# Expert result rows stored in sixteen pieces of 8 partitions instead of four pieces of 32

## The chip, the core and the metric

The kernel runs on one core of one Trainium2 chip. The core has a matrix engine (PE, with its weight loads PEld), a vector engine (DVE), a scalar engine (ACT), GpSimd (POOL) and SyncE (SP), which here does nothing but issue transfers. All transfers of the core run on the same 16 DMA engines. The metric is the device time of one execution in microseconds; a comparison takes the median of several runs.

## The reference

Two pre-norm encoder layers work on 256 tokens of width 1024 in float32. Each has a gated mixer of three attention branches and then a feed-forward part: a dense SwiGLU in layer 0, and eight SwiGLU experts of which each token uses two in layer 1. The change lies in the experts:

```
def swiglu(h, w_gu, w_down):
    g, u = jnp.split(h @ w_gu, 2, axis=-1)
    return (jax.nn.silu(g) * u) @ w_down

def moe_swiglu(h, w_router, w_gu, w_down):
    logits = (ht @ w_router)
    top_val, top_idx = lax.top_k(logits, 2)
    top_w = jax.nn.softmax(top_val, axis=-1)
    ...
    for e in range(8):
        out = out + gates[:, e:e+1] * swiglu(ht, w_gu[e], w_down[e])
```

`w_gu[e]` is 1024 x 7168 and `w_down[e]` is 3584 x 1024, so that one expert's weights are 44.0 MB and the eight of them 352 MB, read once.

## The kernel before, in words

**Layers.** Attention and the dense feed-forward run first, with weight tiles of up to 1 MB (128 partitions x 2048 floats) in a ring of six slots. After the router, the experts are sorted by the number of their tokens and worked on in that order, positions 0 to 7. Position `p` has room for `CAPS[p]` tokens, (96, 64, 64, 96, 96, 96, 96, 64), which the code counts in groups of 32: `GROUPS` is (3, 2, 2, 3, 3, 3, 3, 2). GpSimd scatters the normalised token rows to `picked_rows` in DRAM, one stretch of 96 rows for each position.

**One expert on PE.** `up` (L1763 to L1787) multiplies 32 tiles of `w_gu`, and `down` (L1789 to L1810) 16 tiles of `w_down`. Each weight tile is cut into four column streams, and stream `s` uses PE's rows of output 32s to 32s+31, so that the result of one expert lies in PSUM as 128 partitions = 4 streams x 32 tokens, with 256 columns of the 1024 for each group. Before each tile PE waits for that tile's load: all 16 counts of the slot's semaphore (`moe_tile`, L1468 to L1472). After it, PE raises `w_used`.

**Loads.** SP issues all weight loads in one order into a ring of 16 slots, and before each it waits until PE has used the tile that lay in that slot 16 tiles ago. For position `p` it runs `load_rest(p)` (tiles 16 to 47 of that expert, and among them `load_picked`, the token rows of the next one), then `load_first(p)` (tiles 0 to 15 of the next expert), and then it waits for the copies of the result and issues the stores of position `p` (L658 to L662). The next thing in SP's queue is `load_rest(p + 1)`. Which weights to load is read from `who`.

**Results.** For positions 0 to 6, ACT and DVE copy the result from PSUM to `y_raw` (L1046, L1048, L1441), after waiting for the stores of the position before (L1036, L1439). The stores write `y_raw` to `y_rows` in DRAM: for stream `s`, 32 partitions with `GROUPS[p]` pieces of 1 KB each. When the stores of positions 0 to 6 have landed (L817), GpSimd gathers the two result rows of each token from `y_rows` (L818 to L820), and DVE adds them to `x` (`add_came`, L1401 to L1407). The result of position 7 never goes to DRAM: PE adds its rows by a one-hot product. The overflow rounds behind this are not entered with these inputs.

**Counts.** Every transfer raises its semaphore by 16 in all. `y_stored` begins with `Y_ZEROED` = 48 from three transfers of zeroes, and each position added 16 x `STREAMS` = 64. SP's own transfers, loads and stores, go out on one hardware queue, q1.

Of the kernel before, what the change touches and what calls it, by code (L numbers as in the profile page):

```python
# [42 lines left out]
EXPERTS, EXPERT_DIM = 8, 3584  # L43
# [20 lines left out]
TOKENS = 32  # L64
TOKEN_GROUPS = SLOTS // TOKENS
GROUPS = [cap // TOKENS for cap in CAPS]
SMALL = [p for p in range(EXPERTS) if CAPS[p] < SLOTS]
UNWRITTEN = [p for p in SMALL if p < EXPERTS - 1]
Y_ZEROED = 16 * (1 + len(UNWRITTEN))
STREAMS = 4  # L70
PARTS = 2
Y_STREAM = D_MODEL // STREAMS
STREAM = (COLS, EXPERT_DIM // STREAMS - COLS)
# [124 lines left out]
def build(nc, x_in, norm_gains, w_in, qk_gains, na_rpb, w_branch, w_out, ffn_w_gu, ffn_w_down,  # L198
# [15 lines left out]
    with ExitStack() as ctx:  # L214
# [119 lines left out]
        at = [TOKEN_GROUPS * STREAM[0]]  # L334
# [68 lines left out]
        y_copied, y_stored, came_ready = sem("y_copied"), sem("y_stored"), sem("came_ready")  # L403
# [167 lines left out]
        def _(sp):  # L571
# [72 lines left out]
            def load_round(first_item, first):  # L644
                if not first:
                    with sp.Fori(0, EXPERTS - 1) as e:
                        load_rest(first_item + e, e)
                        load_first(first_item + e, e + 1)
                expert = EXPERTS - 1
                if first:  # L650
                    expert = 0
                    for p in range(EXPERTS - 1):
                        load_rest(p, expert, True)
                        sp.wait_ge(who_ready, 1)
                        expert = sp.value_load(who[0:1, p + 1:p + 2], min_val=0, max_val=EXPERTS - 1)
                        load_first(p, expert)
                        sp.wait_ge(y_copied, p * 2 + 4)
                        rows = by_expert(y_rows)[p][0:CAPS[p], :].rearrange("(b p) n -> p b n", p=TOKENS)  # L658
                        for s in range(STREAMS):
                            ys = y_raw[s * TOKENS:(s + 1) * TOKENS, 0:GROUPS[p] * Y_STREAM]  # L660
                            sp.dma_start(rows[:, :, s * Y_STREAM:(s + 1) * Y_STREAM],  # L661
                                         ys.rearrange("p (b n) -> p b n", b=GROUPS[p])).then_inc(y_stored, 16)  # L662
                load_rest(first_item + (EXPERTS - 1), expert)

# [25 lines left out]
        def _(pool):  # L691
# [122 lines left out]
                                                 h[:, b, :], None).then_inc(dispatched, 16)  # L814

            pool.wait_ge(picked_done, 2 * EXPERTS)
            pool.wait_ge(y_stored, Y_ZEROED + 16 * STREAMS * (EXPERTS - 1))  # L817
            for i in range(2 * BLOCKS):  # L818
                nc.gpsimd.indirect_dma_start(came[i], None, y_rows,
                                             bass.IndirectOffsetOnAxis(ap=came_i[:, i:i + 1], axis=0)).then_inc(came_ready, 16)  # L820
# [3 lines left out]
        def _(act):  # L824
# [103 lines left out]
            for layer in range(DEPTH):  # L928
# [58 lines left out]
                if layer % 2 == 0:  # L987
                    for s in range(FFN_STEPS):
                        gate_tile = used(layer // 2, "g", s)
                        split.dense(gate_tile + 2)  # L990
                        if layer == 0 and 2 <= s < 5:
                            n = NO_ROW // (3 * P)
# [32 lines left out]
            def expert(item, e, more, first):  # L1025
                groups = GROUPS[e] if first else TOKEN_GROUPS
                order = y_order(groups)
                for part in range(PARTS):
                    act.wait_ge(w_used, moe_used(item, MOE_PLACE[("g", part, DC - 1)]))
                    for b in range(groups):  # L1030
                        nc.scalar.activation(act_cols(b, part), bank[b][:, 0:STREAM[part]], ACT.Silu).then_inc(silu_done, 1)  # L1031
                if more:
                    act.wait_ge(w_used, moe_used(item, MOE_PLACE[("u", PARTS - 1, DC - 1)]))
                    picked_out(item + 1, CAPS[e + 1] if first else SLOTS)
                if first:
                    act.wait_ge(y_stored, item * 16 * STREAMS + Y_ZEROED)  # L1036
                for b in order:
                    cols = slice(b * Y_STREAM, (b + 1) * Y_STREAM)
                    if b == order[0]:
                        act.wait_ge(last_y_done, item + 1)  # L1040
                    if b == order[1]:
                        act.wait_ge(w_used, moe_used(item, MOE_TILES - 1))
                    if not (first and more):
                        nc.scalar.copy(y_hi[:, cols], y_place(b)).then_inc(y_hi_ready, 1)
                    elif b == order[0]:
                        nc.scalar.copy(y_raw[:, cols], y_place(b)).then_inc(last_y_copied, 1)  # L1046
                    elif b == order[1]:
                        nc.scalar.copy(y_raw[:, cols], y_place(b)).then_inc(y_copied, TOKEN_GROUPS + 1 - groups)  # L1048
# [5 lines left out]
        def _(dve):  # L1054
# [320 lines left out]
            def expert(item, e, more, first):  # L1375
                groups = GROUPS[e] if first else TOKEN_GROUPS

                def act_product(part):
                    dve.wait_ge(w_used, moe_used(item, MOE_PLACE[("u", part, DC - 1)]))
                    for b in range(groups):  # L1380
                        dve.wait_ge(silu_done, units(item, first) + (part * groups + b + 1))
                        v = act_cols(b, part)
                        nc.vector.tensor_tensor(v, v, bank[3 + b][:, 0:STREAM[part]], ALU.mult).then_inc(act_ready, 1)  # L1383

                def act_out(part):

                    for b in range(groups):
                        dve.wait_ge(act_ready, units(item, first) + (part * groups + b + 1))
                        nc.vector.transpose(actT[part][:, b], act_cols(b, part).rearrange("p (t c) -> p c t", t=TOKENS))\
                            .then_inc(actT_ready, 1)  # L1390

                def add_rows(b):

                    dve.wait_ge(scattered, (on_chip(item) - 1) * BLOCKS + (b + 1))
                    for s in range(STREAMS):
                        v = x[:, b, s * Y_STREAM:(s + 1) * Y_STREAM]
                        nc.vector.scalar_tensor_tensor(out=v, in0=bank[SCATTER_BANKS[b][s]][:, 0:Y_STREAM],
                                                       scalar=gate_now[:, b:b + 1], in1=v,
                                                       op0=ALU.mult, op1=ALU.add).then_inc(banks_read, 1)

                def add_came(i):  # L1401
                    k, b = divmod(i, BLOCKS)
                    dve.wait_ge(came_ready, 16 * 2 * BLOCKS)
                    nc.vector.scalar_tensor_tensor(out=x[:, b, :], in0=came[i], scalar=(w0, w1)[k][:, b:b + 1], in1=x[:, b, :],
                                                   op0=ALU.mult, op1=ALU.add).then_inc(dve_step, 1)
                    steps[0] += 1
                    dve.wait_ge(dve_step, steps[0])  # L1407

                scatters = not (first and more)
                if scatters:  # L1410
                    if first:
                        choose_tokens(last_two[:, 0])
                    else:
                        dve.wait_ge(banks_read, (on_chip(item) - 1) * BLOCKS * STREAMS)
                    nc.vector.tensor_copy(gate_now, last_two[:, 1] if first else gate_x[:, e, :]).then_inc(gate_now_ready, 1)
                    dve.wait_ge(gate_now_ready, on_chip(item))
                    dve.wait_ge(placeT_done, on_chip(item))
                    last = nc.vector.tensor_copy(placeT[:, 0:2 * SEQ], bank[3][:, :])
                    if groups == TOKEN_GROUPS:
                        last = nc.vector.tensor_copy(placeT[:, 2 * SEQ:], bank[4][:, 0:SEQ])  # L1420
                    last.then_inc(placeT_ready, 1)
                    if more:
                        choose_tokens(rank_x[:, e + 1, :])
                for part in range(PARTS):
                    act_product(part)
                    act_out(part)
                if first and not more:
                    for i in range(2 * BLOCKS):
                        add_came(i)
                if scatters:  # L1430
                    for n, b in enumerate(y_order(groups)):
                        cols = slice(b * Y_STREAM, (b + 1) * Y_STREAM)
                        dve.wait_ge(y_hi_ready, y_units(item, first) + (n + 1))
                        nc.vector.tensor_tensor(y_lo[:, cols], y_place(b), y_hi[:, cols], ALU.subtract).then_inc(y_ready, 1)
                    for b in range(BLOCKS):
                        add_rows(b)
                elif groups == TOKEN_GROUPS:
                    dve.wait_ge(w_used, moe_used(item, MOE_TILES - 1))
                    dve.wait_ge(y_stored, item * 16 * STREAMS + Y_ZEROED)  # L1439
                    b = y_order(groups)[2]  # L1440
                    nc.vector.tensor_copy(y_raw[:, b * Y_STREAM:(b + 1) * Y_STREAM], y_place(b)).then_inc(y_copied, 1)  # L1441

# [460 lines left out]
```

## Time and profile before

| what | value |
|---|---|
| three runs | 1496.57, 1497.49, 1500.15 us; median 1497.49 us |
| profiled execution | 1494.15 us, span 1492.4 us, granted clock 0.993 |
| PE busy | 1388.7 us (93% of the span) |
| DVE, ACT, POOL busy | 477.2, 344.8, 102.5 us |
| read from and written to DRAM | 462.38 MB and 9.57 MB |
| chain that ended last | PE 70%, SP's queue 17%, DMA 6%, DVE 4% |

The experts take the stretch from about 629 us to 1480 us. The profile's slices show a DMA rate of 400 to 420 GB/s in nearly all of it, and the granted PE clock at full speed. A busy PE is not a PE at its peak there: one PE instruction of the experts holds a quarter of the array, and four overlap.

### The profile page before, as it was taken

Reading aid. Unit: us, or ns where it says so; the run is one execution under the profiler, and the core shown is the slowest. Engines: PE = TensorE matmul, PEld = TensorE weight load, DVE = VectorE, ACT = ScalarE, POOL = GpSimd, SP = SyncE. Lnnn points to the kernel's source line nnn. Section 1 sums busy time; section 2 is a strip of 40 time slices with the busy share of each in tenths; the row PEclk is TensorE's granted clock in tenths of the full one; section 3 lists DMA queues with packets and bytes.
Section 4 is the critical chain, followed back from the end, with each engine's and each line's share of the span. In section 5 each row is a group of like instructions: output and inputs, shape, how many; then the busy total and the mean of one; then the engine's idle time right before and its main releaser. Section 6 shows DMA issues by size and latency. Waiting matters only on the chain.

```text
span 1492.4 us, 31419 instructions
## 1 busy us (share of the span) xinstructions
PE 1388.7 (93%) x14205; PEld 864.9 (58%) x14205; DVE 477.2 (32%) x697; ACT 344.8 (23%) x502; POOL 102.5 (7%) x128
## 2 busy tenths in 40 slices
PE   6999999999999999799997777999999999999765
PEld 4898889999878889535533113335345345345122
DVE  4775685555468668502000000010020020010021
ACT  4545753333454566200000000000000000000000
POOL 5502000010032000300000000000000000000100
PEclk9999999999999999899999999999999999999998
DMA  9645455655555427799999999999999999999995
GB/s 292 214 148 128 132 193 198 243 201 198 175 165 176 134 93 295 298 362 400 419 417 418 420 418 418 419 417 418 419 418 418 418 418 419 399 418 418 414 417 213
DMA packets 134938, 470.11 MB, mean 315 GB/s; under 512 B 10160, under 2 KB 66384, under 8 KB 106128
## 3 DMA queue, kind: packets, MB, share of 16 engines
q1 hardware_dynamic: 131248, 457.10, 78.6%
q0 software_dynamic: 2176, 6.29, 1.8%
q10 hardware_dynamic: 1376, 4.66, 0.8%
q8 instruction: 113, 1.85, 0.5%
q14 instruction: 25, 0.20, 0.0%
HBM read 462.38 MB, written 9.57 MB: 316 GB/s over the span
## 4 chain that ended last, share of the span: by engine, by line
PE 70%; SPq 17%; DMA 6%; DVE 4%; issue 1%; POOL 1%; ACT 1%; DVEq 0%; ACTq 0%; POOLq 0%
PE bank L1782 22%; PE bank L1804 12%; PE bank L1476 11%; PE bank L1477 10%; PE bank L1478 10%; SPq L616 9%; SPq L621 6%; DMA w_hi<-in_moe_w_down 2%; DMA w_slot<-in_moe_w_gu 1%; DMA w_slot<-in_w_in 1%; DMA w_slot<-in_moe_w_down 1%; SPq L661 1%; PE bank L1512 1%; PE bank L1541 1%; DVE w_slot_lo L515 1%
## 5 line engine op out<-in xcount | busy, mean ns | idle before, releaser
L1782 PE MATMUL bank<-w_slot,a 128*32 128x384 f32 (+1 forms) x4704 | 455.8, 540 | 34.5 <-DMA w_slot<-in_moe_w_gu 33.8
L1782 PEld LDWEIGHTS bank<-w_slot,a 128*32 128x32 f32 x4704 | 151.6, 110 | 333.9 <-issue 249.1
L515 DVE TENSOR_TENSOR w_slot_lo<-w_slot,w_hi_lo 128x2048 fp32r<-128x2048 f32 (+1 forms) x93 | 209.3, 2258 | 108.0 <-ACT w_hi_lo L508 107.2
L508 ACT CAST w_hi_lo<-w_slot 128x2048 fp32r<-128x2048 f32 (+1 forms) x93 | 174.0, 1877 | 126.5 <-PE bank L1478 113.3
L1383 DVE TENSOR_TENSOR a<-a,bank 128x512 f32<-128x512 f32 (+1 forms) x16 | 9.9, 620 | 585.4 <-PE bank L1782 585.4
L1804 PE MATMUL bank<-w_slot,b 128*32 128x256 f32 x2688 | 152.0, 380 | 13.3 <-DMA w_slot<-in_moe_w_down 13.3
L1476 PE MATMUL bank<-w_hi_lo,a_lo 128*128 128x512 f32 x312 | 123.3, 395 | 9.5 <-DVE a_lo L1077 4.7
L1804 PEld LDWEIGHTS bank<-w_slot,b 128*32 128x32 f32 x2688 | 85.6, 110 | 78.0 <-DMA w_slot<-in_moe_w_down 25.6
L1476 PE MATMUL bank<-b_lo,w_hi_lo 128*128 128x256 f32 x448 | 127.0, 283 | 0.8 <-DVE b_lo L1077 0.8
L1477 PE MATMUL bank<-b_lo,w_hi_lo 128*128 128x256 f32 x448 | 126.8, 283 | 0.0
L1478 PE MATMUL bank<-b_lo,w_slot_lo 128*128 128x256 f32 x448 | 126.8, 283 | 0.0
L1477 PE MATMUL bank<-w_slot_lo,a_lo 128*128 128x512 f32 x312 | 122.6, 393 | 0.0
L1478 PE MATMUL bank<-w_hi_lo,a_lo 128*128 128x512 f32 x312 | 122.3, 392 | 0.0
L1476 PE MATMUL bank<-a_lo,w_hi_lo 128*128 128x256 f32 x384 | 112.1, 292 | 1.3 <-DVE w_slot_lo L515 1.3
L1477 PE MATMUL bank<-a_lo,w_hi_lo 128*128 128x256 f32 x384 | 108.5, 283 | 0.0
L1478 PE MATMUL bank<-a_lo,w_slot_lo 128*128 128x256 f32 x384 | 108.4, 282 | 0.0
L1031 ACT ACTIVATE a<-bank 128x512 f32<-128x512 f32 (+1 forms) x16 | 8.7, 544 | 420.2 <-PE bank L1782 420.2
L1476 PEld LDWEIGHTS bank<-b_lo,w_hi_lo 128*128 128x128 f32 x448 | 85.9, 192 | 1.6 <-issue 1.1
L1477 PEld LDWEIGHTS bank<-b_lo,w_hi_lo 128*128 128x128 f32 x448 | 85.9, 192 | 0.5
L1478 PEld LDWEIGHTS bank<-b_lo,w_slot_lo 128*128 128x128 f32 x448 | 85.9, 192 | 0.0
L1804 PE MATMUL bank<-w_slot,a 128*32 128x256 f32 x1344 | 77.6, 384 | 7.8 <-DMA w_slot<-in_moe_w_down 7.6
L1476 PEld LDWEIGHTS bank<-a_lo,w_hi_lo 128*128 128x128 f32 x384 | 73.3, 191 | 11.2 <-issue 8.5
(196 smaller groups left out, 1241.1 us busy)
## 6 DMA issues: line engine op xcount, KB each, us to landing
w_slot<-in_moe_w_gu SPq DMA_DIRECT2D x112, 1024.0 KB, 26.1
w_slot<-in_moe_w_gu SPq DMA_DIRECT2D x112, 768.0 KB, 19.3
w_slot<-in_moe_w_down SPq DMA_DIRECT2D x80, 1024.0 KB, 23.8
w_slot<-in_w_in SPq DMA_DIRECT2D x44, 1024.0 KB, 5.1
w_slot<-in_ffn_w_gu SPq DMA_DIRECT2D x22, 1024.0 KB, 5.0
w_hi<-in_moe_w_gu SPq DMA_DIRECT2D x16, 1024.0 KB, 26.6
w_slot<-in_moe_w_down SPq DMA_DIRECT2D x32, 512.0 KB, 24.0
w_hi<-in_moe_w_down SPq DMA_DIRECT2D x16, 1024.0 KB, 22.7
```

The lines of the kernel that those rows point to most:

```text
L508: nc.scalar.copy(hi_slot[n % HI_RING][:, 0:WIDTH[n]], raw[:, 0:WIDTH[n]]).then_inc(hi_ready, 1)
L515: eng.tensor_tensor(lo, raw, hi, ALU.subtract).then_inc(lo_ready, 1)
L616: sp.dma_start(raw_slot[slot][:, 0:width], moe_w_gu[0, e][c * P:(c + 1) * P, col:col + width])\
L621: sp.dma_start(raw_slot[slot][:, 0:n * D_MODEL].rearrange("p (c n) -> p c n", c=n), rows.rearrange("(p c) n -> p c n", p=P)[:, first:first ...
L661: sp.dma_start(rows[:, :, s * Y_STREAM:(s + 1) * Y_STREAM], ys.rearrange("p (b n) -> p b n", b=GROUPS[p])).then_inc(y_stored, 16)
L1476: nc.tensor.matmul(place, lhs[0], rhs[0], start=first, stop=False)
L1477: nc.tensor.matmul(place, lhs[0], rhs[1], start=False, stop=False)
L1478: return nc.tensor.matmul(place, lhs[1], rhs[0], start=False, stop=last)
L1512: last = nc.tensor.matmul(score_bank(d, e)[:, b * SEQ:(b + 1) * SEQ], qkT[rows, qc, b * P:(b + 1) * P], qkT[rows, kc, :], start=True, stop ...
L1541: last = nc.tensor.matmul(pv_bank(v)[rows, 0:SEQ], v_sb[:, kc, vcol:vcol + HEAD], probT_of(v, g, e)[:, kc, :], start=g == 0 and kc == 0, s ...
L1782: last = nc.tensor.matmul(bank[first_bank + b][s * TOKENS:(s + 1) * TOKENS, 0:width], pickedT[:, c, b * TOKENS:(b + 1) * TOKENS], w[:, s * ...
L1804: last = nc.tensor.matmul(y_place(b)[s * TOKENS:(s + 1) * TOKENS, :], actT[part][:, b, first_chunk + n, :], w[:, col:col + Y_STREAM], star ...
```

## The change

The stores of one position are issued in pieces of `Y_PIECE` = 8 partitions in place of 32: four pieces for each stream, 16 transfers for each position instead of 4, each a quarter as large (24 KB or 16 KB instead of 96 KB or 64 KB). The rows written, their addresses and the runs of 1 KB are the same. The three waits on `y_stored` count 16 x 16 = 256 for each position instead of 64. Nothing else is changed.

```
+Y_PIECE = 8
+Y_STORES = STREAMS * TOKENS // Y_PIECE
...
                         for s in range(STREAMS):
-                            ys = y_raw[s * TOKENS:(s + 1) * TOKENS, 0:GROUPS[p] * Y_STREAM]
-                            sp.dma_start(rows[:, :, s * Y_STREAM:(s + 1) * Y_STREAM],
-                                         ys.rearrange("p (b n) -> p b n", b=GROUPS[p])).then_inc(y_stored, 16)
+                            for t in range(0, TOKENS, Y_PIECE):
+                                at = s * TOKENS + t
+                                ys = y_raw[at:at + Y_PIECE, 0:GROUPS[p] * Y_STREAM]
+                                sp.dma_start(rows[t:t + Y_PIECE, :, s * Y_STREAM:(s + 1) * Y_STREAM],
+                                             ys.rearrange("p (b n) -> p b n", b=GROUPS[p])).then_inc(y_stored, 16)
...
-            pool.wait_ge(y_stored, Y_ZEROED + 16 * STREAMS * (EXPERTS - 1))
+            pool.wait_ge(y_stored, Y_ZEROED + 16 * Y_STORES * (EXPERTS - 1))
...
-                    act.wait_ge(y_stored, item * 16 * STREAMS + Y_ZEROED)
+                    act.wait_ge(y_stored, item * 16 * Y_STORES + Y_ZEROED)
...
-                    dve.wait_ge(y_stored, item * 16 * STREAMS + Y_ZEROED)
+                    dve.wait_ge(y_stored, item * 16 * Y_STORES + Y_ZEROED)
```

## Rows read from the trace of the kernel before

**Rows 1.** Busy time by stretch: us, busy of each engine, clock, DMA share, GB/s.
```profile
core 0: us, PE busy (x) PEld busy (x) DVE busy (x) ACT busy (x) POOL busy (x), PEclk, DMA share, GB/s
781.00:932.00 151.00, 116.80 (x1500) 42.67 (x1492) 8.30 (x12) 4.58 (x11) 0.00 (x0) 1.00 1.02 419
932.00:1017.00 85.00, 83.70 (x967) 31.41 (x968) 8.48 (x12) 3.20 (x7) 0.00 (x0) 1.00 1.02 419
1017.00:1371.00 354.00, 354.00 (x4828) 157.75 (x4829) 26.65 (x39) 14.32 (x33) 0.00 (x0) 1.00 1.01 416
1371.00:1475.00 104.00, 77.75 (x909) 25.56 (x904) 12.19 (x16) 2.33 (x5) 3.81 (x4) 0.98 0.97 399
```

**Rows 2.** The chain that ended last, in order of time: start, us, what.
```profile
984.28 21.55 DMA w_slot<-in_moe_w_down
...
1017.25 26.04 PE bank L1804 x480
1043.29 72.16 PE bank L1782 x768
...
1126.62 26.04 PE bank L1804 x480
...
1452.64 26.30 DMA w_hi<-in_moe_w_down
```

**Rows 3.** PE in order of time near the end: start, us, idle before and its releaser.
```profile
1462.54 1.93 PE L1804 MATMUL bank<-w_slot,b 128*32 128x256 f32 x32 [0.56 <-DMA w_slot<-in_moe_w_down]
...
1469.12 1.07 PE L1804 MATMUL bank<-w_slot,a 128*32 128x256 f32 x16 [1.70 <-DMA w_slot<-in_moe_w_down]
1471.60 4.97 PE L1804 MATMUL bank<-w_slot,a 128*32 128x256 f32 x64 [1.40 <-DMA w_slot<-in_moe_w_down]
```

**Rows 4.** DMA queues between 1017 and 1126 us: packets, MB, share of 16 engines.
```profile
DMA packets 7626, 45.57 MB, mean 418 GB/s; under 512 B 862, under 2 KB 1246, under 8 KB 4026
...
q1 hardware_dynamic: 7612, 45.35, 100.8%
q8 instruction: 12, 0.20, 0.7%
```

**Rows 5.** DMA issues of the whole run: count, KB each, median us to landing.
```profile
w_slot<-in_moe_w_gu SPq DMA_DIRECT2D x112, 1024.0 KB, 26.1
...
w_slot<-in_w_in SPq DMA_DIRECT2D x44, 1024.0 KB, 5.1
...
y_rows<-y SPq DMA_DIRECT2D x20, 96.0 KB, 16.4
...
y_rows<-y SPq DMA_DIRECT2D x8, 64.0 KB, 20.2
...
late<-y_rows,came_i POOLq DMA_INDIRECT x1, 14.3
```

**Rows 6.** SP's issues in order of time: start, us, line, what, count.
```profile
739.45 2.50 SPq L661 DMA_DIRECT2D y_rows<-y  x4
742.13 12.71 SPq L616 DMA_DIRECT2D w_slot<-in_moe_w_gu  x9
...
1054.40 8.94 SPq L661 DMA_DIRECT2D y_rows<-y  x4
...
1268.97 10.61 SPq L661 DMA_DIRECT2D y_rows<-y  x4
```

**Rows 7.** Busy time by stretch ahead of and during the landing of position 3's stores.
```profile
1052.00:1062.00 10.00, 10.00 (x98) 3.00 (x94) 0.00 (x0) 0.00 (x0) 0.00 (x0) 1.00 1.02 423
...
1072.00:1082.00 10.00, 10.00 (x100) 2.99 (x92) 0.00 (x0) 0.00 (x0) 0.00 (x0) 1.00 1.02 417
```

**Rows 8.** The store line by itself (L661): issue to landing of its 28 transfers.
```profile
DMA to landing us min/median/max: 11.4/18.6/21.5
```

**Rows 9.** POOL and DVE in order of time: the gather and the first add.
```profile
1408.22 0.98 POOL L819 DMA_INDIRECT a<-y_rows,came_i  x1 [773.46 <-DMA y_rows<-y]
...
1446.72 1.24 DVE L1404 SCALAR_TENSOR_TENSOR x_sb<-a,pick,x_sb 128x1024 f32<-128x1024 f32 x1
```

## The prediction

> **What bounds the kernel now.** I read the busy times by stretch first, then the chain of waits, then the DMA views. In every stretch of the experts the DMA engines are full: a share of about 1 at 416 to 419 GB/s from 781 to 1371 us [rows 1]. What PE does beside it goes by the expert's size. In 781 to 932 us (positions 1 and 2, two groups) PE is busy for 116.80 of 151 us and idles for weights; in 1371 to 1475 us (position 7, two groups) for 77.75 of 104; in 1017 to 1371 us (three groups) it is never idle [rows 1]. The chain says the same: it runs through a load until 1005.83 (984.28 + 21.55), then through PE without a gap, and ends in the load of 1452.64 [rows 2].
>
> The two limits lie close together in the middle. From one chain row of down products to the next, PE takes 1126.62 - 1017.25 = 109.37 us for an expert of three groups [rows 2]. The DMA queues moved 45.57 MB in 109 us, all they can [rows 4]. So PE's freedom from waits between 1017 and 1371 us is no wide margin, and what the DMA engines lose or gain over the whole stretch is settled in the DMA-bound last expert: the last weights land when the DMA engines have moved everything ahead of them.
>
> PE waits for all sixteen counts of a load, so the slowest of the sixteen engines ends the wait. Near the end, loads make PE wait 0.56 us as a rule, and now and then 1.70 or 1.40 us [rows 3]. 
>
> **The change part by part.**
>
> *What is stored, and where it lies.* 20 stores of 96 KB and 8 of 64 KB are 2432 KB [rows 5], or 19 groups of 128 KB (positions 0 to 6). On sixteen engines that is 152 KB each; one engine moves 418 / 16 = 26.1 GB/s [rows 4]; so the stores hold each engine for 152 x 1024 / 26100 = 5.96 us, which is 0.94 us for each expert of three groups. That these small rows cost no more than their bytes is seen in the rate: 417 GB/s where the stores of position 3 land, 423 just ahead [rows 7].
>
> *What the pieces do.* A transfer is dealt to the engines by partitions. A piece of 32 can give each of sixteen engines two; a piece of 8 can occupy eight engines at most, and I take it that it is the same eight each time. Then eight engines carry 304 KB (11.92 us) and eight carry nothing: +5.96 us for one half, -5.96 us for the other. Stores and refills share these engines, so the sign hangs on whether the eight that store are the eight that refill.
>
> [...]
>
> *Which half.* No view gives a packet's engine. [...]
>
> *With different halves.* In one expert of three groups, the refill eight now carry 12.2 / 8 = 1.5 us of refills + 0.94 us of stores = 2.5 us beyond weights; afterwards 1.5. The other eight carry 0.94 now and 1.9 afterwards. So at the least the slowest engine gains 2.5 - 1.9 = 0.6 us for each such expert, over 19/3 of them 3.5 us; at the most 0.94 us, or 5.96 in all, as long as the early eight live on the lead they have. They have one, for they have run ahead since the first experts, and a refill seems to cost more than its own packet, so I take 5.5 us. PE doesn't eat the gain: between 1017 and 1371 us it can't go faster, but the last expert is DMA-bound, and there what the engines saved earlier comes back as weights that land earlier.
>
> *SP's side.* Twelve more issues for each position. Unhindered, four took 2.50 us, 0.6 each [rows 6], so 7.5 us more for SP before `load_rest` of the next position. Queued behind them are weight loads only. The cover is the queue: a load is issued 26.1 us (median) before it lands [rows 5]. Bounds: 0, while this cover stands, and 12 x 10.61 / 4 = 32 us an expert by the slowest issue seen [rows 6], where the cover would be gone. I take 0, since an issue as slow as that is SP waiting for room in the full queue, and pieces a quarter as large should need a quarter of the room.
>
> *The waits.* The three waits count more but wait for the same bytes. ACT and DVE need the stores of a position an expert later, about 109 us, against a landing after 21.5 us at most [rows 8]. GpSimd's gather starts at 1408.22, and its first use is at 1446.72 [rows 9]: 38 us apart, against 14.3 us from issue to landing for the gather's slowest transfer [rows 5] and the 7.5 us by which the stores may be issued later. Cost 0.
>
> *Sum.* -5.5 us: the profiled execution would go from 1494.15 to 1488.7 us. The runs' median lies 3.3 us above that execution, and I carry the difference over: 1497.49 - 5.5 = 1492.0 us.
>
> **The rivals.**
>
> *The same half.* The stores gather on refilling engines; if one of the refill engines is among the eight, it is enough, since the slowest one counts. [...] Price: 5.96 us, all of it, because the late engines are never idle in this stage: 1503.5. If eight neighbouring partitions also read slower together, by as much again, 1509.5.
>
> *All sixteen still share.* The pieces are dealt by rows and not by partitions, or successive pieces take turns among the halves. For: a piece has 24 or 16 rows of 1 KB, enough for sixteen engines. Against: nothing in the trace. Then nothing moves: 1497.5.
>
> *The queue counts transfers.* At 8.94 / 4 = 2.2 us from issue to issue [rows 6] and 26.1 us to landing [rows 5], about 12 transfers are in flight; if that is a number of places and not of bytes, sixteen pieces fill all of them with 288 KB, 0.7 us of work, and the engines run dry until a load comes through an empty queue, 5.1 us as in the dense stage [rows 5]. With four issues still to go at 0.6 us, less the 0.7: some 6 to 7 us an expert, of which PE's surplus hides little; over seven about +40 us: 1537. Against: four stores of under 100 KB among the twelve leave no dip in the rate now [rows 7].
>
> [...]
>
> **How the numbers follow.** A measurement here can tell about 0.3%, 4.5 us, from no change. Different halves: 0.50, of which 0.40 over 4.5 us and 0.10 under (3.5 is its lower end). The same half: 0.27, of which 0.26 is over 4.5 us. All sixteen: 0.15. Counted places: 0.08. So faster 0.40, the same 0.10 + 0.01 + 0.15 = 0.26, slower 0.26 + 0.08 = 0.34. The likeliest case alone gives 1490 to 1494.5. The range that leaves out two in ten goes from 1489.5 to 1506: outside lie the counted places, the doubled price of the same half, and a rest below.
>
> **What would show it.** In the changed profile: 112 store issues of 24 or 16 KB in the list of DMA issues; in 1017 to 1371 us still PE without a gap; in 1371 to 1475 us and in 781 to 932 us fewer waits of PE for loads, by 1 to 6 us in all. With the same half, those waits are longer by as much, and PE begins to wait in 1017 to 1371 us too. Slices below 400 GB/s behind the stores would show counted places. The forecast is wrong if the waits grow, and its mechanism is wrong if the time moves but PE's waits for loads don't.

## The result, and the profile after

| | before | after |
|---|---|---|
| median of four runs | 1497.03 us (1494.62 to 1500.15) | 1508.35 us (1507.31 to 1511.94) |
| profiled execution, its span | 1494.15 us, 1492.4 us | 1507.31 us, 1505.5 us |
| from PE's first expert tile to just ahead of its 10041st instruction from there, near the end of position 7 | 842.10 us | 853.62 us |

The ratio is 1.0072, with an interval of 1.0053 to 1.0092: 11.3 us slower. The forecast was 5.5 us faster, and the time lies above the range. Of the 13.1 us between the two spans, 3.0 lie ahead of the experts (PE's first expert tile starts at 632.46 us in place of 629.45), where nothing was changed; two single executions differ by as much. The stretch of the last row is 11.5 us longer, and what follows it 1.4 us shorter: the loss is in the expert stage.

The stretches of [rows 1], after:

```profile
core 0: us, PE busy (x) PEld busy (x) DVE busy (x) ACT busy (x) POOL busy (x), PEclk, DMA share, GB/s
781.00:932.00 151.00, 117.29 (x1444) 42.06 (x1440) 8.28 (x12) 4.21 (x10) 0.00 (x0) 0.98 1.02 417
932.00:1017.00 85.00, 81.30 (x916) 28.87 (x912) 7.36 (x11) 3.58 (x8) 0.00 (x0) 1.00 1.01 410
1017.00:1371.00 354.00, 352.05 (x4760) 155.02 (x4752) 27.83 (x41) 13.95 (x32) 0.00 (x0) 1.00 1.00 406
1371.00:1475.00 104.00, 78.25 (x960) 27.17 (x956) 12.20 (x16) 2.70 (x6) 3.80 (x4) 1.00 1.00 409
```

The DMA rate between 1017 and 1371 us has gone from 416 to 406 GB/s, and PE, which had no gap there, now idles for 354.00 - 352.05 = 1.95 us. The 10 GB/s are 3.5 MB in 354 us, or 8.5 us of moving at 416. The last stretch shows more, not less (409 in place of 399): its loads come later, so that more of them fall into it.

What PE waits for in the expert stage (us in total, times, longest), before:

```profile
PE bank L1782 <- DMA w_slot<-in_moe_w_gu: 33.8, 54, 1.7
PE bank L1804 <- DMA w_slot<-in_moe_w_down: 20.8, 31, 1.7
```

and after:

```profile
PE bank L1786 <- DMA w_slot<-in_moe_w_gu: 38.9, 57, 2.5
PE bank L1808 <- DMA w_slot<-in_moe_w_down: 22.8, 34, 2.1
```

Together 7.1 us more of waits, and the longest has grown from 1.7 to 2.5. That is where the loss shows. Of the 853.62 - 842.10 = 11.5 us, 5.3 stand as busy time (785.69 us for the same 10040 PE instructions, 9952 of them of the experts, that took 780.40), which the views don't take apart, and 6.2 as idle time (the other waits are 0.9 us less).

SP's issues around the stores of position 3, which [rows 6] show before, and the two issue rows that answer to the stores in [rows 5]:

```profile
1056.09 7.76 SPq L618 DMA_DIRECT2D w_hi<-in_moe_w_gu  x2
1063.89 18.27 SPq L665 DMA_DIRECT2D y_rows<-y  x16
1082.68 6.11 SPq L618 DMA_DIRECT2D w_slot<-in_moe_w_gu  x9
```

```profile
y_rows<-y SPq DMA_DIRECT2D x80, 24.0 KB
y_rows<-y SPq DMA_DIRECT2D x32, 16.0 KB
```

Sixteen stores hold SP for 18.27 us where four held it for 8.94. The rate around them, to be held against [rows 7]:

```profile
1064.00:1074.00 10.00, 10.00 (x100) 3.04 (x96) 0.00 (x0) 1.57 (x3) 0.00 (x0) 1.00 1.01 419
1074.00:1084.00 10.00, 10.00 (x96) 3.00 (x92) 0.00 (x0) 0.00 (x0) 0.00 (x0) 1.00 0.72 288
1084.00:1094.00 10.00, 10.00 (x104) 3.18 (x100) 1.08 (x2) 0.00 (x0) 0.00 (x0) 1.00 0.98 368
```

While the stores pass, the engines are busy for 0.72 of their time and move 288 GB/s in place of 417. Such dips follow the stores of six of the seven positions, as this row of the profile's page shows (40 slices of the span, before and then after; after, 403, 400, 372, 391, 381 and 393 from the 21st slice on):

```profile
GB/s 292 214 148 128 132 193 198 243 201 198 175 165 176 134 93 295 298 362 400 419 417 418 420 418 418 419 417 418 419 418 418 418 418 419 399 418 418 414 417 213
GB/s 284 202 156 131 131 194 196 245 198 194 187 151 177 129 94 309 299 364 404 419 403 418 416 416 419 400 417 418 372 418 418 391 420 417 381 419 418 393 418 254
```

Such dips were to show that the queue counts transfers. Which engines run dry has to be read from the sixteen landing marks of a load, which the views fold into one. The load issued at 1082.7 us, right behind the stores, lands so (us, sorted):

```
load ahead of the stores   1078.7 1078.7 1079.0 1079.1 1079.2 1079.3 1079.5 1080.1 1080.1 1080.3 1081.2 1081.4 1082.2 1083.2 | 1086.7 1087.7
load behind the stores     1087.2 1087.2 1087.2 1087.2 1087.2 1087.3 1087.3 1087.3 1087.3 1087.3 1087.3 1087.3 1087.6 1087.6 | 1091.1 1092.2
```

Fourteen engines land it together, some 4.5 us after its issue, where before the change loads of this size take 19.3 (median): their queues had run empty. Two are 4 to 5 us behind them, and they had work all the time: their last marks of the load ahead, 1086.7 and 1087.7, come after the issue of the load behind it. Between 1083 and 1084 us the sixteen engines are busy for 0.15 of their time, which is 2.4 engines:

```profile
1083.00:1084.00 1.00, 1.00 (x12) 0.26 (x8) 0.00 (x0) 0.00 (x0) 0.00 (x0) 1.00 0.15 60
```

PE waits for the last mark, so those two set the time, and the dip in the rate is the others waiting with nothing to move. (Before, PE goes on at 1469.12 us [rows 3], 0.04 us behind the sixteenth mark of its load and 1.88 us behind the fifteenth; the table below has them.) The last marks of the two loads lie 4.42 us apart (unrounded). A load of 768 KB takes 1.88 (the distance to the last mark of the next load), so the slowest engine spends 4.42 - 1.88 = 2.54 us on the stores of this position. Before, the same difference gives 0.97 us. This measure, "the slowest engine's time for the stores", is what the experiments are read by.

What the prediction said of refills and of late and early engines is read from the same marks, in the kernel before (us, sorted):

```
load issued at 739.1     750.05 750.20 750.35 750.47 750.49 750.78 751.11 751.12 751.69 751.88 751.88 752.02 752.21 752.73 753.01 753.34
load issued at 1434.5    1451.34 1451.35 1451.38 1451.54 1451.57 1451.76 1452.65 1452.69 | 1461.46 1461.48 1461.74 1461.88 1461.94 1462.09 1462.17 1462.50
load issued at 1443.4    1455.17 1455.18 1455.22 1455.38 1455.41 1455.60 1456.50 1456.52 | 1465.27 1465.31 1465.55 1465.69 1465.77 1465.92 1466.01 1466.31
load issued at 1445.6    1456.44 1456.45 1456.49 1456.64 1456.66 1456.86 1457.73 1457.77 | 1466.53 1466.57 1466.81 1466.93 1466.99 1467.17 1467.24 1469.08
```

Of the first of these loads the sixteen marks lie within 3.29 us; of the second, 64 packets of q8 later, eight lie within 1.35 us and 8.77 us ahead of the other eight. So the two groups of eight drifted apart, and the packets of q8 are put down to the late one. From the third of these loads to the fourth, of 512 KB each, fifteen marks step by 1.22 to 1.27 us and the sixteenth by 2.77, some 1.5 us more. Between the two lies one packet of q8, at 1466.78 us, of 16384 bytes and 1.075 us. (One of q14, at 1467.54, of 8192 bytes and 0.309 us, falls between two marks of the early eight that lie 3.15 us apart, where the marks beside them step by some 2.5.) The wait of 1.70 us that ends at 1469.12 is for the mark of 1469.08, and that of 1.40 us for the next load, whose sixteenth mark comes at 1471.55, 1.84 us behind its fifteenth.

### The profile page after: what moved, and what is told of

Same layout as the page of the kernel before. It is cut to its first block, busy times and chain, and to the rows that moved or that the text cites. A ratio compares the mean times of both kernels' runs of the same rounds, so it can differ in the third digit from the quotient of the medians.

```text
span 1505.5 us, 31503 instructions
## 1 busy us (share of the span) xinstructions
PE 1394.6 (93%) x14205; PEld 865.8 (58%) x14205; DVE 481.2 (32%) x697; ACT 344.7 (23%) x502; POOL 101.6 (7%) x128
## 4 chain that ended last, share of the span: by engine, by line
PE 58%; SPq 22%; DMA 12%; DVE 4%; issue 2%; POOL 1%; ACT 1%; DVEq 0%; ACTq 0%; POOLq 0%
PE bank L1786 14%; SPq L618 12%; PE bank L1480 11%; PE bank L1481 10%; PE bank L1482 10%; PE bank L1808 9%; SPq L665 6%; DMA w_slot<-in_moe_w_gu 6%; SPq L623 4%; DMA w_slot<-in_moe_w_down 3%; DMA w_slot<-in_w_in 1%; DMA w_hi<-in_moe_w_down 1%; PE bank L1516 1%; PE bank L1545 1%; DVE w_slot_lo L517 1%
## 5 line engine op out<-in xcount | busy, mean ns | idle before, releaser
L517 DVE TENSOR_TENSOR w_slot_lo<-w_slot,w_hi_lo 128x2048 fp32r<-128x2048 f32 (+1 forms) x93 | 213.4, 2301 | 109.0 <-ACT w_hi_lo L510 108.2
## 6 DMA issues: line engine op xcount, KB each, us to landing
w_hi<-in_moe_w_down SPq DMA_DIRECT2D x16, 1024.0 KB, 22.3
```

The lines of the kernel that those rows point to most:

```text
L517: eng.tensor_tensor(lo, raw, hi, ALU.subtract).then_inc(lo_ready, 1)
```

## The experiments

Three theories stood. **T1**: each transfer costs an engine's queue a price of its own, whatever its bytes. **T2**: the bytes are gathered on eight engines (the rival "same half"). **T3**: SP is held up, or the queue has so many places (the rival "the queue counts transfers"). The expectations call them Theory 1, 2 and 3. All runs below are compared with runs of the kernel before on the same chip.

**Eight stores of 16 partitions**, so that all sixteen engines still share each (896 marks for the 56 stores, sixteen each).

```
-Y_PIECE = 8
+Y_PIECE = 16
```

> Eight stores of 16 partitions for each position, in place of sixteen of 8. Theory 1 (each store costs every engine that it occupies at least about 0.158 us, however few bytes it has there; read from the kernel after, where sixteen stores took 2.53 us of the slowest engine's time for three groups and for two): 8 x 0.158 = 1.26 us against 0.93 (three groups) and 0.62 (two) before, five and two times: +2.9 us against the kernel before. Theory 2 (the loss is bytes gathered on eight engines, and eight neighbouring partitions read slowly): all sixteen engines share again, 0 us. Theory 3 (the queue's places: sixteen stores hold SP up and the engines run dry behind them): about half of the loss, +5 us.

1495.70 us against 1495.66, ratio 0.9995 (0.9980 to 1.0009): no change. SP's time for the stores hardly grew, and the rate stands:

```profile
1058.50 9.58 SPq L665 DMA_DIRECT2D y_rows<-y  x8
```

```profile
1070.00:1080.00 10.00, 10.00 (x100) 3.12 (x96) 0.00 (x0) 0.00 (x0) 0.00 (x0) 1.00 1.02 416
```

T1 in its first form (a price on every transfer) misses: eight stores take the slowest engine 0.98 us, which is about their bytes (0.94). T3 misses as well.

**Sixteen stores of 16 partitions and half the columns.** The number of the change, without gathering: every store runs on all sixteen engines (1792 marks for the 112 stores, sixteen each).

```
-Y_PIECE = 8
+Y_PIECE = 16
+Y_COLS = 128
...
+                                for c in range(0, Y_STREAM, Y_COLS):
...
+                                    sp.dma_start(rows[t:t + Y_PIECE, :, col:col + Y_COLS],
+                                                 ys[:, :, c:c + Y_COLS]).then_inc(y_stored, 16)
```

> Sixteen stores for each position as in the kernel after, but each of 16 partitions and half of the columns of each group (runs of 512 bytes), so that all sixteen engines share each store and the bytes for each engine are as before. Theory 1 (a price for each store and engine): 16 x 0.158 = 2.53 us on every engine, +11.9 us against the kernel before, as in the kernel after. Theory 2 (bytes on eight engines): 0 us. Theory 3 (places of the queue): +10 to +12 us, as after.

1505.48 us, ratio 1.0070 (1.0048 to 1.0093): 9.8 us slower, within the error as much as the change itself. The stretches:

```profile
932.00:1017.00 85.00, 81.88 (x935) 29.28 (x930) 8.47 (x12) 3.58 (x8) 0.00 (x0) 1.00 1.02 411
1017.00:1371.00 354.00, 352.17 (x4760) 154.72 (x4756) 26.71 (x39) 13.96 (x32) 0.00 (x0) 1.00 1.00 408
```

The same rate, the same idle time as after the change, and the slowest engine's time is 2.53 us, as there. So the number of transfers suffices, and T2 isn't needed for the loss. T3 foretold the same time here; but the load behind the stores of position 3 was issued at 1080.7 us, and the slowest engine landed the load ahead of them at 1084.9, so it was not kept waiting by SP.

**Thirty-two stores of 8 partitions and half the columns.**

```
 Y_PIECE = 8
+Y_COLS = 128
...
```

> Thirty-two stores for each position, of 8 partitions and half of the columns of each group: the same bytes on the same eight engines as the kernel after, in twice as many stores. Theory 1: 32 x 0.158 = 5.06 us against 0.93 and 0.62 before, +29.5 us against the kernel before. Theory 2: as after, +11 us. Theory 3: SP is held up twice as long, +20 to +25 us.

1529.34 us, ratio 1.0233 (1.0210 to 1.0255): 33.7 us slower, somewhat above T1's 29.5, far from T2, and above T3's 20 to 25. SP's hold has to be weighed here, for SP issued the load behind position 3's stores at 1094.9, after the last mark of the load ahead (1093.0). But packets of 512 B, the stores, kept moving until 1097.2, more than a microsecond after the first packets of the new load (1095.9): the last engines still had stores ahead of it. PE's longest wait is now 5.8 us, as long as the slowest engine's time for 32 stores:

```profile
PE bank L1789 <- DMA w_slot<-in_moe_w_gu: 56.6, 60, 5.8
```

**Sixteen stores of 8 partitions, issued by ACT** on its own queue, q10, where SP issued them. Bytes, number and engines are those of the change.

```
-                                sp.dma_start(rows[t:t + Y_PIECE, :, s * Y_STREAM:(s + 1) * Y_STREAM],
...
+                if first and more:
+                    act.wait_ge(y_copied, item * 2 + 4)
...
+                            act.dma_start(rows[t:t + Y_PIECE, :, s * Y_STREAM:(s + 1) * Y_STREAM],
```

> The sixteen stores of 8 partitions as in the kernel after, but issued by ACT on its own queue after its copies, so that SP goes on with the weight loads at once. Theory 1: the engines have the same work, +10 to +12 us against the kernel before. Theory 2: the same, +10 to +12 us. Theory 3 (SP held up): the loss is gone, 0 to +2 us.

1498.23 us, ratio 1.0019 (1.0007 to 1.0031): only 2.6 us slower. T1 as it then stood (each store takes the engine's time) and T2 both miss. ACT issues the sixteen in 5.87 us, and the rate stays at 417 GB/s:

```profile
741.51 5.87 ACTq L1052 DMA_DIRECT2D y_rows<-y  x16
```

```profile
1017.00:1371.00 354.00, 353.31 (x4804) 156.43 (x4800) 26.70 (x39) 13.95 (x32) 0.00 (x0) 1.00 1.01 417
```

T1 was mended to this: the price, about 0.2 us for each of N stores less 0.7 (2.5 us for sixteen and 5.7 for thirty-two, where 2.53 to 2.56 and 5.82 were measured), lies on the queue of an engine and not on the engine, which would move other queues' packets meanwhile. It would show only where it exceeds the bytes.

**The sixteen stores on all engines, issued by ACT**, as a test of that form, and **the four stores of before, issued by ACT**, as its control. The edit of the first, against the run of sixteen on SP:

```
-                                    sp.dma_start(rows[t:t + Y_PIECE, :, col:col + Y_COLS],
+                                act.dma_start(rows[t:t + Y_PIECE, :, col:col + Y_COLS],
```

> The sixteen stores of the run x16all (16 partitions, half the columns, all sixteen engines), issued by ACT on its own queue. In x16all they cost the slowest engine 2.53 us in place of 0.93. Theory 1, now in this form (a store costs an engine about 0.2 us of its queue's time, N of them 0.2 N - 0.7 us where that is more than the bytes, and while one queue waits so, the engine serves the other queue): bytes per engine as before, so 0 to +1.5 us against the kernel before. If the price were on the engine and not on the queue: +10 us, as x16all. Theory 2, for what is left in act8 (+2.8 us there: bytes gathered on eight engines): nothing is gathered here, so less than act8. Theory 3 (SP held up): 0 us.

> The four stores of 32 partitions of the kernel before, issued by ACT on its own queue: the control for both ACT runs. Theory 1: four stores cost their bytes alone on either queue, 0 us against the kernel before, within 1.5 us. Theory 3 (SP's issue of the stores costs time): faster by 1 to 3 us, since SP issues no store at all.

Sixteen: 1495.18 us against 1495.01, ratio 0.9994 (0.9979 to 1.0010). Four: 1495.09 us, ratio 1.0004 (0.9985 to 1.0022). Both are no change: on another queue sixteen stores are as cheap as four. The 9.8 us of SP's sixteen are gone, and between 1017 and 1371 us PE is without a gap again:

```profile
1017.00:1371.00 354.00, 354.00 (x4828) 158.35 (x4830) 26.71 (x39) 14.32 (x33) 0.00 (x0) 1.00 1.02 418
```

What is left of the change on ACT's queue, 2.6 us (about 1 to 5 by its interval), I put down to the gathering, the one thing in which the two runs of sixteen on ACT differ beside the length of a row. That is argued by exclusion, and the bytes on eight engines would have made it 5.96 us; why it is less stays open.

**SP's part by itself.** The four stores are kept, and SP issues three stores of 2 partitions behind each, to a buffer that nobody reads, so that its queue takes sixteen transfers. Each of the small ones leaves three marks (252 for 84), as two engines and the rest of the sixteen counts would.

```
+Y_EXTRA = 3
...
+                            for i in range(Y_EXTRA):
...
+                                sp.dma_start(aside[row:row + 2, 0:Y_STREAM],
+                                             y_raw[s * TOKENS:s * TOKENS + 2, 0:Y_STREAM]).then_inc(y_stored, 16)
```

> The four stores of the kernel before, on SP, with twelve small ones among them: 2 partitions x 1 KB each into a buffer that nobody reads, so that SP issues sixteen stores for each position as in the kernel after, but twelve of them occupy two engines at most. Theory 3 (SP held up by sixteen issues, or a queue that counts transfers): +10 to +12 us against the kernel before, as after. Theory 1: fourteen engines have the work of the kernel before; the two have 16 stores, 2.5 us in place of 0.93 for each position. If these two are not among the eight that fetch PE's instructions: 0 to +2 us; if they are: +10 us, and then the run p25 has to be slower too.

1495.69 us, ratio 0.9991 (0.9975 to 1.0007): no change, and no dip:

```profile
1070.00:1080.00 10.00, 10.00 (x100) 3.05 (x96) 0.00 (x0) 0.00 (x0) 0.00 (x0) 1.00 1.02 419
```

Sixteen issues of SP cost nothing by themselves: T3 falls, as far as places are counted for the queue as a whole. For SP's time it is a weaker test, since these sixteen held SP for 13.4 us and those of the change for 18.27; there the landing marks speak against T3. That the two engines which carry all sixteen don't show would be explained by a lead that they had to use up; which engines they are, no view tells.

**The same with 16 partitions**, so that the small stores run on all engines: twelve more, and twenty more, each 16 x 512 B.

```
-                                sp.dma_start(aside[row:row + 2, 0:Y_STREAM],
+                                sp.dma_start(aside[row:row + 16, 0:Y_STREAM // 2],
```

> The four stores of 32 partitions are kept, and behind each SP issues three stores of 16 partitions x 512 B to a buffer that nobody reads: sixteen stores a position on SP's queue, all of them on sixteen engines, with 96 KB more in all, or 6 KB on each engine, 0.23 us at 26.1 KB/us. Price per store (0.2 us for each of 16, less 0.7, where that exceeds the bytes): 2.5 us a position in place of 0.93 (three groups) or 0.62 (two), so 5 x 1.6 + 2 x 1.9 = +11.8 us, as with sixteen pieces of the result. Price per row of 512 B to 1 KB (0.053 us, from the pieces of half the columns: 48 rows an engine, 2.53 us): 24 + 12 = 36 rows, 1.9 us, so +6.8 us. Bytes alone: 7 x 0.23 = +1.6 us, not to be told from nothing.

> The same with five small stores behind each of the four: 24 stores a position. Price per store: 0.2 x 24 - 0.7 = 4.1 us in place of 0.93 or 0.62, so 5 x 3.2 + 2 x 3.5 = +23 us. Price per row: 24 + 20 = 44 rows, 2.3 us, so +10.4 us. Bytes alone: 7 x 0.39 = +2.7 us.

Twelve: 1507.57 us against 1495.07, ratio 1.0079 (1.0055 to 1.0103), 12.5 us. Twenty: 1517.34 us, ratio 1.0162 (1.0132 to 1.0191), 22.3 us. T1's 11.8 and 23 us are met; the price by rows (6.8 and 10.4) and the bytes (1.6 and 2.7) are not. The stretch from 1017 to 1371 us, with twelve, then with twenty:

```profile
1017.00:1371.00 354.00, 352.05 (x4760) 154.72 (x4756) 27.89 (x41) 13.96 (x32) 0.00 (x0) 1.00 1.01 411
```

```profile
1017.00:1371.00 354.00, 349.15 (x4696) 151.65 (x4688) 30.46 (x45) 13.96 (x32) 0.00 (x0) 1.00 1.00 403
```

**Is it the write to DRAM?** The twelve small transfers go to a spare buffer in SBUF, once from SBUF, as shown, and once from `constants` in DRAM.

```
-        aside = nc.dram_tensor("aside", (EXPERTS * STREAMS * Y_EXTRA * 16, D_MODEL), F32).ap()
+        aside = sb("aside", Y_EXTRA * Y_STREAM // 2)
...
+                                sp.dma_start(aside[at:at + 16, col:col + Y_STREAM // 2],
+                                             y_raw[at:at + 16, 0:Y_STREAM // 2]).then_inc(y_stored, 16)
```

> As tiny12 (four stores kept, three small transfers of 16 partitions x 512 B behind each, on SP's queue), but the twelve small ones go from SBUF to a spare buffer in SBUF in place of one in DRAM. If the price per store is that of any transfer on the queue: +11.8 us, as there. If it is that of a write to DRAM (the engine's queue stands until the last row has arrived there): nearly nothing, 0 to +2 us, for by bytes the twelve are 0.23 us a position.

> As tinysb, but the twelve small transfers read 512 B x 16 rows of a constant from DRAM into the spare buffer in SBUF. Price of any transfer: +11.8 us. Price of a write to DRAM: 0 to +2 us.

From SBUF 1507.23 us against 1495.84, ratio 1.0071 (1.0048 to 1.0093); from DRAM 1507.03 us, ratio 1.0081 (1.0057 to 1.0106). Both some 11 us slower, with no write to DRAM in the twelve: the small transfers of all three kinds cost alike on that queue. The stretch from 1017 to 1371 us, from SBUF, then from DRAM:

```profile
1017.00:1371.00 354.00, 351.82 (x4760) 154.64 (x4752) 28.21 (x41) 13.96 (x32) 0.00 (x0) 1.00 1.01 411
```

```profile
1017.00:1371.00 354.00, 351.99 (x4760) 154.42 (x4753) 26.70 (x39) 13.95 (x32) 0.00 (x0) 1.00 1.01 411
```

**Fewer engines.** Pieces of 25 and 7 partitions, eight stores a position, meant to keep the stores off the late engines.

```
+Y_SIZES = ((0, 25), (25, 7))
...
+                            for t, size in Y_SIZES:
```

> Each stream's 32 partitions in two stores of 25 and 7 partitions: 25 can be dealt evenly to five engines, 7 to seven, so that with eight stores for each position about five engines carry most bytes (15 + 3 runs of 1 KB for each stream) and nine carry none. Theory 1: 8 stores cost 0.9 us at most, so bytes decide: 4 x 18 KB x 0.039 us = 2.8 us on the five engines, three groups, 0 on the nine, 0.93 on each before. In the kernel after, two engines alone stayed behind, so that two of its eight storing engines also fetch PE's instructions. If these two are not among the first five: the fetching engines lose 0.9 us of work an expert, -3 to -5 us against the kernel before. If they are: 2.8 - 0.93 = 1.9 us for each position more, +11 us. Theory 3: eight issues, 0 to +3 us.

1499.65 us, ratio 1.0022 (1.0006 to 1.0039): slower by 4.6 us by the medians and 3.3 by the ratio, neither of the two answers that T1 expected. T3's 0 to +3 lies near it, but here too the load behind position 3's stores was issued (1079.2) before the slowest engine had landed the load ahead (1081.9). From position 3 on the slowest engine's time for the stores is 3.0 to 3.7 us. By bytes, five engines with 5 x 4 + 4 = 24 partitions x 3 KB = 72 KB are 2.8 us, if the seven engines of the small pieces have the five of the large ones among them, which no view shows. So here gathering is the bound: eight transfers show no price of their number beside their bytes (0.98 us for eight on sixteen engines, three groups), and engines fall behind by their bytes. These times are not a loss that adds up, because the engine that comes last is another one. From the last mark of the load behind one position's stores to the last mark of the load ahead of the next position's stores it is 105.5 to 107.2 us before the change, where the last engine is also refilled, and here 104.6 to 104.7 from position 1 on, so that by its pace the last engine has no refills. Over the whole, from the last mark ahead of position 0's stores to the last mark behind position 6's (the first column holds the load behind each burst too):

```
                          across stores      between them   together, us
before                    19.5               636.5          656.0
25 and 7 partitions       29.9               628.9          658.8
after                     31.4               634.5          665.9
```

The 2.8 us more are most of the loss. The expectation left out that the engines which gather can become the slowest without being refilled.

The slowest engine's time for the stores, and whatever small transfers go with them, over the kernels (median of the five positions of three groups; the two of two groups; bytes are those of three groups):

```
kernel                         transfers, on   KB an engine   by bytes   three groups   two groups, us
before                          4, sixteen     24             0.94       0.96           0.64  0.62
16 partitions                   8, sixteen     24             0.94       0.98           0.94  0.91
16 partitions, half columns    16, sixteen     24             0.94       2.53           2.54  2.51
after                          16, eight       48             1.88       2.56           2.54  2.51
4 + 12 small to DRAM           16, sixteen     30             1.18       2.62           2.56  2.53
4 + 12 small, SBUF to SBUF     16, sixteen     30             1.18       2.46           2.54  2.53
4 + 12 small loads             16, sixteen     30             1.18       2.32           2.57  2.56
4 + 20 small to DRAM           24, sixteen     34             1.33       4.28           4.22  4.42
8 partitions, half columns     32, eight       48             1.88       5.82           5.82  6.13
```

The times follow the number and not the bytes, from sixteen on: from 16 to 32 transfers each adds (5.82 - 2.56) / 16 = 0.20 us, and positions of two groups, with a third fewer bytes, take as long as those of three. None of the versions beats the kernel before; the four stores issued by ACT only match it.

## Why the prediction was wrong

**The failed step is the sum's only term: the gain of 5.5 us from stores that leave the engines that set the time.** It failed twice: two of these engines kept their stores, and the stores were priced by bytes. "That these small rows cost no more than their bytes is seen in the rate" holds for four stores, on which it was read. The step carried it over to sixteen: eight engines were to carry 11.92 us in all, 1.88 us for a position of three groups, and they measure 2.56 us, and the same with fewer bytes. Against before this is 5 x (2.56 - 0.96) + 2 x (2.53 - 0.63) = 11.8 us for an engine that stores and sets the time; the runs show 11.3. The number accounts for nearly all of it: the same sixteen on all engines lose 9.8 us, and what is put down to bytes gathered on eight engines is 2.6 us, seen only where the number is free. Two figures of the same part were off as well: 0.6 us for each of 19/3 experts are 3.8 us and not 3.5, and a refill puts its engine back by some 1.5 us, by the marks, where the working took the 1.0 of its packet (it suspected more).

**"Different halves" fell.** That the eight engines of a piece are other ones than the eight that are refilled was a guess, and the 5.5 us hung on it: no run shows it, and in its place the marks show two late engines that store and are refilled. With different halves the late engines would have been rid of their stores, 0.94 us for each expert, and by the prediction's own sum the time would have dropped. The landing marks leave two engines late, and these two are in both sets. They carry the stores, since behind each burst their marks step by some 4.4 us where a load's bytes are 1.88. And they are refilled: between the stores of positions 3 and 4 each of them is put back once by 1.5 us, right behind packets of q8 at 1127.85 and 1136.47 us (marks of six loads in a row, in us; the other fourteen lie at least 1.4 us ahead):

```
load issued at    1104.6    1105.9    1107.5    1109.2    1109.7    1114.3
last but one      1125.54   1128.02   1130.49   1132.96   1135.45   1139.48
last              1126.51   1130.52   1133.02   1135.50   1137.99   1140.53
```

From load to load of 1 MB these marks step by 2.47 to 2.54 us, but for one step of the last, 4.01 us (1126.51 to 1130.52), with the packet of q8 at 1127.85 in it, and one of the last but one, 4.03 us (1135.45 to 1139.48), with that at 1136.47. Each of the two packets took 1.02 us. No view gives a packet's engine: which engine it put back is read from the marks. The rival "same half" said of this case that one such engine is enough; there were two. Its price of 5.96 us was half of what came, because it too was reckoned from bytes. The signs that the prediction named for it came: the waits grew, by 7.1 us, and PE began to wait between 1017 and 1371 us.

**The piece of 8 does occupy eight engines.** `y_stored` received 1008 marks for the 112 stores, nine each, which is read as eight engines and one for the rest of the sixteen counts; before, 448 marks for the 28 stores, sixteen each. A piece has 24 or 16 rows of 1 KB, so that it was dealt by its partitions and not by its rows. Pieces of 25 and 7 give seven marks a store on the mean, as five and seven engines would, (5 + 1 + 7 + 1) / 2.

**SP's cover held where it counted.** Before, a store's issue took 0.31 to 0.87 us with six to eight of SP's transfers still to land (position 0), and 2.12 to 2.43 us with ten (position 3), as a full queue would have it; what SP waits for, no view shows. The sixteen issues took 18.27 us in place of 8.94, 1.14 us each where a quarter of 2.24 would be 0.56, and the weights behind them were issued later. The two engines that set the time had work all along; for the fourteen others the cover was gone. SP's issues alone cost nothing (0.9991).

**"The queue counts transfers"** foretold the slices under 400 GB/s and was weighed by them, and they came; but the engines that ran dry were those with a lead, and 11.3 us is not 40. The sentence that took such slices for its proof asked too little: a mean over sixteen engines doesn't tell whether the one that counts was idle.

**The waits** cost nothing, as forecast: GpSimd's gather starts at 1423.48 us, and its first use at 1461.21 is behind a wait for PE, not for it.

## What to carry to other kernels

In these kernels, what a burst of small transfers on the loads' queue held up the slowest engine went by their number from sixteen on, and not by their bytes: 2.53 us for sixteen on all engines, whose bytes are 0.94 us, 4.28 for twenty-four and 5.82 for thirty-two, while four and eight took 0.96 and 0.98 us, about their bytes. If small stores can't be merged, put them on another queue than the loads that set the time: here sixteen on all engines cost 9.8 us on the loads' queue and nothing that could be measured on ACT's (0.9994). And look for the slowest of the sixteen engines before reading a mean DMA rate: both the loss and its absence were decided there.

## What the runs showed of the hardware

- With sixteen small stores on q1 the loads of q1 are held up (408 GB/s between 1017 and 1371 us, ratio 1.0070), while the same stores on q10 leave 418 GB/s and a ratio of 0.9994. By these two runs the price lies on one queue of an engine and not on the engine.
- It is there for stores to DRAM, for copies inside SBUF and for loads from DRAM alike (1.0079, 1.0071, 1.0081 for twelve more), and it follows the number of transfers that an engine's queue takes, 0.20 us for each beyond sixteen. Eight are hidden by their bytes or nearly in positions of three groups (0.98 us for 0.94) and begin to show in those of two (0.94 and 0.91 us, where four take 0.64 and 0.62). What in the queue takes these 0.2 us stays open.
- Of the two sets of eight, only the engines that are in both set the time, by the landing marks: behind the stores of position 3 the other fourteen ran empty, and the mean DMA rate fell to 288 GB/s over 10 us, without that being the loss.
- A packet of q8, an instruction refill, has 16384 bytes and lasts 1.07 us (mean of 113, before and after); one falls on every 257 instructions of PE and its weight loads (median). Where the marks can be told apart, it puts one mark of sixteen back by some 1.5 us (2.77 us in place of 1.24 before, 4.01 and 4.03 in place of 2.48 after).
